# A two-layer diffusion backbone on eight cores: attention units taken in pairs, norm steps and sums moved in the issue order

## The chip, the cores and the metric

The kernel runs on the 8 cores of one Trainium2 chip. Each core takes 4 of 32 context sequences and 1 of 8 latent samples; no core needs another's data. The metric is the device time in microseconds of the slowest core. Five queues matter: TensorE (PE; its weight loads are PEld), VectorE (DVE), ScalarE (ACT), GpSimd (POOL, which also issues the weight transfers) and SyncE (SP, transfers of activations).

## The reference

Two layers over context tokens (1024 per core, "h=0") and latent tokens (1024 per core, "h=1"). Layer 0 is a Fourier mixer beside grouped-query attention, layer 1 a short gated convolution; each is followed by a ConvFFN. Everything is modulated, and every sub-layer ends in a post-norm:

```python
def conv_mixer(h, w_in, conv_w, w_out):
    bg, cg, xin = jnp.split(h @ w_in, 3, axis=-1)
    return (bg * conv3_centred(cg * xin, conv_w)) @ w_out

def block_attention(q, k, v):     # latents: 1024 queries, 1024 + 512 keys, 8 heads of 64, 2 KV heads
    s = jnp.einsum('bqkgd,bskd->bkgqs', q, k) * HEAD_DIM ** -0.5
    return jnp.einsum('bkgqs,bskd->bqkgd', jax.nn.softmax(s, axis=-1), v)

def post_norm_residual(x, out, gate, g, b):
    return layer_norm(DEEPNORM_ALPHA * x + gate[:, None, :] * out, g, b)
```

## The kernel before

Activations lie transposed (8 chunks of 128 features by 1024 tokens, fp32) and weights stream through five slots. Each engine has its own program, written out in order by hand; they meet only in semaphores. An engine that waits holds up all that stands behind it in its queue.

**The latents' attention** (TensorE line 767, ScalarE 1040, VectorE 1542) runs over 96 units: 8 blocks (a pair of heads by 512 queries) of 12 key tiles. A unit is two score matmuls of 64 rows by 512 columns (`scores`, in banks 0 and 1 or 2 and 3 by turns), one exponential on ScalarE over 1024 columns (`exponential`), and eight value matmuls of 65 columns (`values_sample`). TensorE issues scores of unit u+2, then the values of unit u, and behind them two matmuls of the context's output projection (`output_part`, 128 in all, up to unit 56, `OUT_END`). The scores' banks are freed by the exponential of two units before. At a block's end VectorE divides by the sums (`normalise`), TensorE transposes (`turn_back`) and VectorE copies back (`put_back`), which frees the value banks. In 16 units TensorE also does 24 small matmuls for layer 1's modulation (`ADA1_AT`); their weights (w_ada) come through the slots.

**The first post-norm** (context, layer 0) lies in the same 96 units. VectorE adds the projection to x (`output_half`), makes squares and sums, then `total_sums`; TensorE averages over features by a matmul with ones (`stats_half`, two halves, both in banks 6 and 7); VectorE makes the variance (`variance_half`), ScalarE the root (`root_first`, line 981, between two exponentials) and VectorE the eight chunks (`normalise_first`, three instructions of 1024 columns each, every third unit). Only then can the context's ConvFFN start.

**The other post-norms** are generators, advanced by `step(norm)` between the instructions of the next stage. On VectorE (line 1351): one step for mean and variance, one for mean times root, then for each chunk d a step "xr" (times the root) and a step "n" (plus the mean term; behind it "out" for chunk d-1, which waits for ScalarE's h(d-1)). So n(d) is step 4+2d. On ScalarE (line 992): a step for the mean's square, one for the root, two empty ones, then for each d a step h(d), which waits for n(d), and an empty one. So h(d) is step 5+2d.

**The mixers** (TensorE line 798, ScalarE 1047, VectorE 1568) run over 8 channels of 128. TensorE makes three parts of 16 matmuls each, in four pairs of banks by turns. ScalarE copies part 1 (xb); VectorE multiplies part 0 by it (u), which frees part 0's banks; ScalarE scales the middle tap (cmid); VectorE adds two taps and multiplies by part 2 (cact). Mixer 0 carries the post-norm of the latents' first ConvFFN, mixer 1 that of the context's gated convolution. Both engines make one step ahead of channel 0 and then three per channel.

**The last projection** goes in blocks of 512, 256 and 256 tokens (line 573). The sums over features of a finished block (`mean_owed`, `squares_owed`) are issued behind chunk 0 of the next block, and wait there for VectorE's `total_sums`; VectorE then carries the finished block's norm through the next block.

Of the kernel before, what the change touches and what calls it, by code (L numbers as in the profile page):

```python
# [145 lines left out]
def place_loads(known):  # L146

    slot, before, busy = {}, {}, {}
    for i, (name, done) in enumerate(LOADS):
        if i < NSLOT or known is None:  # L150
            n = i % NSLOT
        else:
# [9 lines left out]
FILL_AT = {0: ("tr", 6), 2: ("ch", 0, 0), 3: ("ch", 0, 1), 5: ("ch", 1, 0), 6: ("ch", 1, 1), 8: ("ch", 2, 0),  # L162
           9: ("ch", 2, 1), 11: ("ch", 3, 0), 12: ("ch", 3, 1), 14: ("tr", 7), 15: ("mod",)}
UNITS = 96
ADA1_AT = {6: 0, 14: 1, 22: 2, 30: 3, 38: 4, 46: 5, 52: 6, 56: 7, 60: 8, 62: 9, 64: 10, 68: 11, 72: 12, 74: 13, 78: 14,
           85: 15}


# [44 lines left out]
def emit(known):  # L213
# [106 lines left out]
    def bank(b, n=512):  # L320
        return PSall[:, b * 512:b * 512 + n]
# [71 lines left out]
    def tensor_program(pe):  # L393
# [179 lines left out]
        def project(l, h, which, nK, late):  # L573

            nonlocal owed
            for b, (t0, n) in enumerate(blocks_of(l, h, which)):
                if (l, h, which, b) == LAST + (0,):
                    first_two()
                if (l, which) == (1, "mix"):
                    first_two_mix(h)  # L580
                for d in range(8):
                    if ((l, h, which, b) == LAST + (0,) or (l, which) == (1, "mix")) and d < 2:
                        continue
                    if n <= 512:
                        claim([d % 4], ("z", l, h, which, b, d))
                    else:
                        claim([2 * (d % 2), 2 * (d % 2) + 1], ("z", l, h, which, b, d))
                    out = pr_out(l, h, which, d, n)
                    m = min(n, 512)
                    if which == "mix":  # L590
                        name, w0 = ("wo", l, h, d // 2), 1024 * (d % 2)
                    else:
                        name, w0 = ("dn", l, h, d), 0
                    w = wslot(*name)
                    pe.wait_ge("w", *name)
                    tail = late if d == 0 else 0
                    for k0, k1 in ((0, nK - tail), (nK - tail, nK)):
                        for t in range(0, n, m):
                            for kc in range(k0, k1):
                                if which == "ffn":  # L600
                                    pe.wait_ge("act", l, h, kc)
                                    src = actT
                                elif l == 1:
                                    pe.wait_ge("cact", h, kc)
                                    src = actT
                                else:
                                    if kc < 4:
                                        pe.wait_ge("fo", h, kc, 0)
                                        pe.wait_ge("fo", h, kc, 1)
                                    else:  # L610
                                        for jb, (j, _, _, _) in enumerate(jobs_of(h)):
                                            if j == kc - 4:
                                                pe.wait_ge("attn", h, jb)
                                    src = hh[h]
                                ins = mm(out[:, t:t + m], w[:, w0 + 128 * kc:w0 + 128 * kc + 128],
                                         src[:, kc, t0 + t:t0 + t + m], start=kc == 0, stop=kc == nK - 1)
                    ins.then_inc(*C.inc("pe_done", "pr", l, h, which, b, d))
                    mean_owed()
                    squares_owed()
                    if d == 7:  # L620
                        owed = (l, h, which, b)

# [144 lines left out]
        def attention_sample():  # L767

            scores(1, 0, 0)
            scores(1, 1, 1)  # L770
            for u in range(UNITS):
                if u + 2 < UNITS and (u == 1 or u % 12 != 1):
                    scores(1, u + 2, u % 2)
                g0, g1, g2 = OUT_SPAN[u]
                if u % 12 == 0:
                    jb = u // 12
                    output_part(g0, g1)
                    if 0 < jb < 6:
                        turn_back(1, jb - 1)
                    output_part(g1, g2)  # L780
                    if jb > 0:
                        scores(1, u + 3, (u + 1) % 2)
                    claim([value_bank(jb), value_bank(jb) + 1], ("attn", 1, jb))
                    raw = 0
                    values_sample(u)
                else:
                    values_sample(u)
                    output_part(g0, g2)
                if u in ADA1_AT:
                    ada_mms(1, ADA1_AT[u], bank(value_bank(u // 12))[:, 300 + 6 * raw:306 + 6 * raw], False)  # L790
                    raw += 1
                if u >= 72 and u % 12 == 3:
                    turn_back(1, u // 12 - 1)
                if u in (OUT_END + 5, OUT_END + 8):
                    stats_half(0 if u == OUT_END + 5 else 1)
            turn_back(1, 7)

        def mixer_conv(h):
# [54 lines left out]
    def scalar_program(act):  # L853
# [186 lines left out]
        def attention_sample():  # L1040

            for u in range(UNITS):
                exponential(1, u)
                if u == OUT_END + 10:
                    root_first()

        def mixer_conv(h, norm):
            step(norm)
            for c in range(8):
                u, y = conv[2 * (c % 3)], conv[2 * (c % 3) + 1]  # L1050
                act.wait_ge("wc", h, c, 1)
                for ev in ring.next(c % 3, ("cact", h, c)) + summed:
                    act.wait_ge(*ev)
                activate(y, pair(wc_pair(c, 1)), AF.Copy).then_inc(*C.inc("act_done", "xb", h, c))
                act.wait_ge("u", h, c)
                activate(y, u, AF.Identity, scale=vslice("convc", 8 + c, 1)).then_inc(*C.inc("act_done", "cmid", h, c))
                for _ in range(3):
                    step(norm)
            drain(norm)

# [57 lines left out]
    def vector_program(dve):  # L1118
# [423 lines left out]
        def attention_sample():  # L1542

            for u in range(UNITS):
                if u % 12 == 0 and 0 < u < 72:
                    put_back(1, u // 12 - 1)
                if u >= 72 and u % 12 == 4:
                    put_back(1, u // 12 - 1)
                for d in range(8):
                    if u == OUT_DONE[d, 0] + 1:  # L1550
                        output_half(d, 0)
# [4 lines left out]
                            output_sum(d)  # L1556
                if u == OUT_END + 3:
                    total_sums(0, 0, "mix", 0, 0, T)
                if u in (OUT_END + 6, OUT_END + 9):
                    variance_half(0 if u == OUT_END + 6 else 1)  # L1560
                at = u - OUT_END - 11
                if at >= 0 and at % 3 == 0 and at // 3 < 8:
                    normalise_first(at // 3)
                if u % 12 == 11:
                    normalise(1, u // 12)
            put_back(1, 7)

        def mixer_conv(h, norm):
            step(norm)
            for c in range(8):  # L1570
# [13 lines left out]
                dve.wait_ge("ctap2", h, c)  # L1584
                dve.wait_ge("wc", h, c, 2)
                tt(actT[:, c, :], pair(wc_pair(c, 2)), y, ALU.mult).then_inc(*C.inc("dve_done", "cact", h, c))
                for _ in range(2 if c > 0 else 3):
                    step(norm)
            drain(norm)

# [394 lines left out]
```

## Time and profile before

| what | value |
|---|---|
| runs of the kernel before (3) | 1527.47, 1670.93, 1789.79 us; median 1670.93 us |
| profiled execution | 1525.2 us; span of the slowest core 1523.6 us |
| spans of the eight cores | 1518.8 to 1523.6 us |
| mean granted TensorE clock | 0.974 to 0.978 |
| TensorE busy | 1425.9 us, 94% |
| VectorE busy | 1057.3 us, 69% |
| ScalarE busy | 655.4 us, 43% |
| GpSimd busy | 487.2 us, 32% |

Busy time is the share of the span in which an engine ran an instruction; it is a mean over stages with different limits. A timeline row gives the start and the length of a group of like instructions, then, in brackets, how long the engine stood idle ahead of it and who released it. Line 404 is the helper that issues matmuls, 862 the one for activations, 1120, 1123, 1126 and 1129 those for VectorE; such rows are told apart by their tiles (out<-in): `x` in the attention also holds the exponentials' output, `convr` the work tiles, `actr` the gated products.

A row of stretches gives the stretch, its length, each engine's busy time with its instructions, the granted clock as a share of 2.4 GHz (0.50 is 1.2 GHz), the DMA share and GB/s.

### The profile page before, as it was taken

How to read it: one execution, taken by the hardware profiler on the slowest of the kernel's cores; microseconds unless marked ns; L12 is line 12 of the kernel's file. 1: busy time of each engine (PE TensorE's matmuls, PEld its weight loads, DVE VectorE, ACT ScalarE, POOL GpSimd, SP SyncE). 2: the span in 40 equal slices, each digit the busy share in tenths (PEclk: the TensorE clock that was granted, in tenths of full speed). 3: DMA queues.
4: the chain of work that ended last, by engine and by line, in shares of the span. 5: the costliest groups of instructions: out<-in, count | busy, mean ns of one | idle time of the engine just before them, and what ended most of it. 6: DMA issues, size and time to landing. Idle time of an engine off the chain costs nothing.

```text
span 1523.6 us, 22245 instructions; the slowest of 8 cores (1518.8 to 1523.6 us)
## 1 busy us (share of the span) xinstructions
PE 1425.9 (94%) x8322; PEld 683.5 (45%) x8322; DVE 1057.3 (69%) x1127; ACT 655.4 (43%) x730; POOL 487.2 (32%) x385
## 2 busy tenths in 40 slices
PE   1789789889999999999999999999999999999996
PEld 0345444444444444444444444444444444444465
DVE  0267744588777697999524977977998525999557
ACT  0344578774444333555312423424555313444324
POOL 1135403203444432444331004005344332354322
PEclk9999889889999999999999999999999999999998
DMA  9967637976444533444544335334444533579202
GB/s 192 241 141 114 100 57 127 145 147 125 83 71 83 100 66 56 82 71 77 103 78 73 71 63 98 62 57 77 75 79 79 96 66 65 109 136 187 45 29 83
DMA packets 39769, 145.03 MB, mean 95 GB/s; under 512 B 5360, under 2 KB 9968, under 8 KB 39408
## 3 DMA queue, kind: packets, MB, share of 16 engines
q0 software_dynamic: 29584, 122.57, 47.2%
q1 hardware_dynamic: 10080, 21.05, 4.6%
q8 instruction: 68, 1.11, 0.3%
q14 instruction: 37, 0.30, 0.1%
HBM read 252.52 MB, written 9.44 MB: 172 GB/s over the span
## 4 chain that ended last, share of the span: by engine, by line
PE 85%; DVE 6%; DMA 4%; ACT 3%; issue 2%; POOL 0%; DVEq 0%; ACTq 0%; POOLq 0%
PE psall L404 84%; DMA slot<-w_ada 3%; DVE convr L1120 2%; DVE x L1120 1%; ACT convr L862 1%; DMA slot<-w_qkv 1%; ACT x L862 1%; DVE convr L1243 0%; DVE h L1126 0%; DVE x L1123 0%; DVE h L1129 0%; PE psall L711 0%; ACT rstd L862 0%; DVE x L1129 0%; ACT actr L862 0%
## 5 line engine op out<-in xcount | busy, mean ns | idle before, releaser
L404 PE MATMUL psall<-h,slot 128*128 128x512 bf16 x3840 | 843.5, 380 | 0.4 <-issue 0.4
L404 PEld LDWEIGHTS psall<-h,slot 128*128 128x128 bf16 x3840 | 372.0, 98 | 441.7 <-issue 3.8
L1123 DVE SCALAR_TENSOR_TENSOR convr<-psall,vec,convr 128x1023 f32<-128x1023 f32 (+1 forms) x352 | 447.2, 1280 | 70.0 <-ACT convr L862 51.1
L862 ACT ACTIVATE convr<-psall,vec 128x1024 f32<-128x1024 f32 x176 | 196.0, 1114 | 295.4 <-POOL actr L1675 152.3
L404 PE MATMUL psall<-actr,slot 128*128 128x512 bf16 (+1 forms) x1378 | 294.5, 376 | 2.4 <-DVE x L1123 2.4
L1123 DVE SCALAR_TENSOR_TENSOR x<-psall,dv,x 128x1024 f32<-128x1024 f32 (+2 forms) x88 | 86.9, 991 | 207.9 <-PE psall L404 207.8
L1675 POOL TENSOR_TENSOR actr<-convr 128x1024 bf16<-128x1024 f32 x88 | 208.4, 2368 | 26.5 <-ACT convr L862 23.0
L404 PEld LDWEIGHTS psall<-actr,slot 128*128 128x128 bf16 x1378 | 134.7, 98 | 160.8 <-issue 3.4
L862 ACT ACTIVATE convr<-x 128x1024 f32<-128x1024 f32 (+2 forms) x72 | 62.2, 866 | 265.2 <-DVE x L1123 256.7
L1657 POOL DMA_DIRECT2D slot<-w_up x88 | 51.3, 583 | 384.2 <-PE psall L404 373.9
L1120 DVE TENSOR_TENSOR x<-x,rstd 128x1024 f32<-128x1024 f32 (+2 forms) x160 | 168.0, 1068 | 3.0 <-ACT rstd L862 0.5
L1733 POOL TENSOR_TENSOR convr<-convr 128x1024 f32<-128x1024 f32 (+2 forms) x60 | 125.1, 2085 | 115.3 <-ACT convr L862 101.9
L862 ACT ACTIVATE x<-psall,negb 128x1024 bf16<-128x1024 f32 x112 | 120.7, 1116 | 21.7 <-PE psall L404 21.3
L862 ACT ACTIVATE convr<-convr 128x1024 f32<-128x1024 f32 (+1 forms) x120 | 99.3, 827 | 16.9 <-DVE convr L1123 15.2
L404 PE MATMUL psall<-slot,h 128*128 128x512 bf16 (+1 forms) x384 | 80.3, 366 | 15.3 <-DMA slot<-w_f 7.2
L404 PE MATMUL psall<-x 128*128 128x65 bf16 (+1 forms) x960 | 77.1, 248 | 9.4 <-ACT x L862 8.9
L862 ACT ACTIVATE convr<-psall 128x640 f32<-128x640 f32 (+2 forms) x56 | 39.2, 731 | 93.0 <-PE psall L404 77.4
L1120 DVE TENSOR_TENSOR convr<-convr,x 128x1024 f32<-128x1024 f32 (+5 forms) x60 | 62.9, 1048 | 6.6 <-DVE x L1123 2.0
L404 PEld LDWEIGHTS psall<-x 128*128 128x128 bf16 (+1 forms) x960 | 40.6, 101 | 59.6 <-issue 58.0
L862 ACT ACTIVATE h<-x,dv 128x1024 bf16<-128x1024 f32 x40 | 49.3, 1232 | 38.7 <-DVE x L1120 38.7
L404 PEld LDWEIGHTS psall<-slot,h 128*128 128x128 bf16 x384 | 37.7, 101 | 50.9 <-issue 25.6
L404 PE MATMUL psall<-actr,x 128*128 128x256 bf16 (+2 forms) x458 | 56.1, 281 | 0.1
(84 smaller groups left out, 749.2 us busy)
## 6 DMA issues: line engine op xcount, KB each, us to landing
slot<-w_up POOLq DMA_DIRECT2D x88, 512.0 KB, 5.6
slot<-w_ada POOLq DMA_DIRECT2D x32, 768.0 KB, 10.6
slot<-w_down POOLq DMA_DIRECT2D x25, 704.0 KB, 7.2
slot<-w_conv POOLq DMA_DIRECT2D x16, 768.0 KB, 7.5
x<-xT SPq DMA_DIRECT2D x16, 512.0 KB, 13.8
slot<-w_out POOLq DMA_DIRECT2D x16, 512.0 KB, 5.6
yT<-x SPq DMA_DIRECT2D x8, 512.0 KB, 5.7
x<-w_down POOLq DMA_DIRECT2D x5, 704.0 KB, 14.4
```

The source lines that it names most:

```text
L404: return pe.e.matmul(*a, **k)
L862: return act.e.activation(out=out, in_=in_, func=func, scale=scale, bias=bias)
L1120: return dve.e.tensor_tensor(out=out, in0=in0, in1=in1, op=op)
L1123: return dve.e.scalar_tensor_tensor(out=out, in0=in0, scalar=scalar, in1=in1, op0=op0, op1=op1)
L1657: pool.e.dma_start(out=slots[SLOT_OF[name]][:, 0:n], in_=src).then_inc(*C.inc("slot%d_in" % SLOT_OF[name], "w", *name))
L1675: return pool.e.tensor_tensor(out=out, in0=in0, in1=in1, op=ALU.mult)
L1733: pool.e.tensor_tensor(out=sacc[:, 0:n], in0=zsq[0][:, 0:n] if d == 1 else sacc[:, 0:n], in1=zsq[d % 2][:, 0:n], op=ALU.add).then_inc(*C.i ...
```

## The change

Five edits; the program computes the same.

1. TensorE's attention loop takes two units at a time: scores of u+2 and u+3, then values of u and u+1, then the projection matmuls and w_ada matmuls of both. Two w_ada groups move from units 22 and 46 to 20 and 44. The transposes of the last blocks come two units behind a block's end.
2. VectorE's `normalise` at a block's end comes ahead of that unit's projection work and of everything of the post-norm.
3. The second half of the sums comes at `OUT_END`+9 (it was 8), its variance at +10 (9), the root behind exponential +13 (10), `normalise_first` from +14 on (11).
4. In the mixers ScalarE makes four norm steps per channel in place of three, and VectorE one before the taps and three behind cact (two before, except in channel 0).
5. In the last projection's blocks of 256, the sums owed are issued behind chunk 1 in place of chunk 0.

```diff
-ADA1_AT = {6: 0, 14: 1, 22: 2, 30: 3, 38: 4, 46: 5, 52: 6, ...
+ADA1_AT = {6: 0, 14: 1, 20: 2, 30: 3, 38: 4, 44: 5, 52: 6, ...
 # TensorE, project
-                    mean_owed()
-                    squares_owed()
+                    if n > 256 or d > 0:
+                        mean_owed()
+                        squares_owed()
 # TensorE, attention_sample
-            for u in range(UNITS):
-                if u + 2 < UNITS and (u == 1 or u % 12 != 1):
-                    scores(1, u + 2, u % 2)
-                g0, g1, g2 = OUT_SPAN[u]
+            for u in range(0, UNITS, 2):
+                if u + 2 < UNITS:
+                    scores(1, u + 2, 0)
+                    scores(1, u + 3, 1)
                 if u % 12 == 0:
                     jb = u // 12
+                    g0, g1, g2 = OUT_SPAN[u]
                     output_part(g0, g1)
                     if 0 < jb < 6:
                         turn_back(1, jb - 1)
                     output_part(g1, g2)
-                    if jb > 0:
-                        scores(1, u + 3, (u + 1) % 2)
                     claim([value_bank(jb), value_bank(jb) + 1], ("attn", 1, jb))
                     raw = 0
-                    values_sample(u)
-                else:
-                    values_sample(u)
-                    output_part(g0, g2)
-                if u in ADA1_AT:
-                    ada_mms(...)
-                    raw += 1
-                if u >= 72 and u % 12 == 3:
+                values_sample(u)
+                values_sample(u + 1)
+                if u >= 72 and u % 12 == 2:
                     turn_back(1, u // 12 - 1)
-                if u in (OUT_END + 5, OUT_END + 8):
-                    stats_half(0 if u == OUT_END + 5 else 1)
+                for v in (u, u + 1):
+                    if v % 12 != 0:
+                        output_part(OUT_SPAN[v][0], OUT_SPAN[v][2])
+                    if v in ADA1_AT:
+                        ada_mms(...)
+                        raw += 1
+                    if v in (OUT_END + 5, OUT_END + 9):
+                        stats_half(0 if v == OUT_END + 5 else 1)
 # ScalarE, attention_sample
-                if u == OUT_END + 10:
+                if u == OUT_END + 13:
                     root_first()
 # ScalarE, mixer_conv
-                for _ in range(3):
+                for _ in range(4):
                     step(norm)
 # VectorE, attention_sample
+                if u % 12 == 11:
+                    normalise(1, u // 12)
                 ...
-                if u in (OUT_END + 6, OUT_END + 9):
+                if u in (OUT_END + 6, OUT_END + 10):
                     variance_half(0 if u == OUT_END + 6 else 1)
-                at = u - OUT_END - 11
+                at = u - OUT_END - 14
                 if at >= 0 and at % 3 == 0 and at // 3 < 8:
                     normalise_first(at // 3)
-                if u % 12 == 11:
-                    normalise(1, u // 12)
 # VectorE, mixer_conv
-                for _ in range(2 if c > 0 else 3):
+                for _ in range(3):
                     step(norm)
```

## Rows read from the trace of the kernel before

**Rows 1.** The page: chain that ended last, share of the span by engine
```profile
PE 85%; DVE 6%; DMA 4%; ACT 3%; issue 2%; POOL 0%; DVEq 0%; ACTq 0%; POOLq 0%
```

**Rows 2.** TensorE's waits from 340 us on: total us, times, longest
```profile
PE psall L404 <- DVE convr L1120: 4.2, 3, 2.6
PE psall L404 <- DVE x L1123: 2.4, 2, 1.2
```

**Rows 3.** Timeline, TensorE, one unit: start us, us, instructions, [idle before <-releaser]
```profile
212.36 0.39 PE L404 MATMUL psall<-x 64*128 64x512 bf16 x2
212.68 0.41 PE L404 MATMUL psall<-x 128*128 128x65 bf16 x8
212.94 0.59 PE L404 MATMUL psall<-h,slot 128*128 128x512 bf16 x2
213.46 0.39 PE L404 MATMUL psall<-x 64*128 64x512 bf16 x2
```

**Rows 4.** Timeline, ScalarE's exponentials, and the scores that wait for one
```profile
212.85 1.11 ACT L862 ACTIVATE x<-psall,negb 128x1024 bf16<-128x1024 f32 x1
...
282.27 4.13 ACT L862 ACTIVATE x<-psall,negb 128x1024 bf16<-128x1024 f32 x4 [0.56 <-PE psall L404]
283.53 0.39 PE L404 MATMUL psall<-x 64*128 64x512 bf16 x2 [0.34 <-ACT x L862]
```

**Rows 5.** Timeline, TensorE, ScalarE and VectorE around the first post-norm
```profile
286.94 0.38 PE L711 MATMUL psall<-cbfs,convr 128*128 128x128 bf16 x4 [2.00 <-DVE convr L1120]
...
298.41 1.15 ACT L862 ACTIVATE rstd<-rstd,epsln 128x1024 f32<-128x1024 f32 x1 [3.32 <-DVE rstd L1123]
300.88 1.23 DVE L1120 TENSOR_TENSOR rstd<-rstd 128x1024 f32<-128x1024 f32 x1 [2.56 <-ACT rstd L862]
...
331.62 0.81 DVE L1126 TENSOR_SCALAR h<-x,dv 128x1024 bf16<-128x1024 f32 x1
```

**Rows 6.** Timeline, VectorE, first mixer, channels 0 and 1
```profile
838.83 2.55 DVE L1120 TENSOR_TENSOR x<-x,rstd 128x1024 f32<-128x1024 f32 x2
841.50 1.23 DVE L1120 TENSOR_TENSOR convr<-psall,convr 128x1024 f32<-128x1024 f32 x1
...
844.07 2.67 DVE L1123 SCALAR_TENSOR_TENSOR convr<-convr,vec 128x1020 f32<-128x1020 f32 x2 [0.21 <-ACT convr L862]
846.91 1.23 DVE L1120 TENSOR_TENSOR actr<-psall,convr 128x1024 bf16<-128x1024 f32 x1 [0.17 <-DVE convr L1123]
848.05 1.21 DVE L1120 TENSOR_TENSOR x<-x,rstd 128x1024 f32<-128x1024 f32 x1
...
849.91 1.22 DVE L1120 TENSOR_TENSOR x<-x,rstd 128x1024 f32<-128x1024 f32 x1
851.86 1.23 DVE L1120 TENSOR_TENSOR convr<-psall,convr 128x1024 f32<-128x1024 f32 x1 [0.73 <-ACT convr L862]
```

**Rows 7.** Timeline, ScalarE, the same stretch
```profile
849.36 1.24 ACT L862 ACTIVATE h<-x,dv 128x1024 bf16<-128x1024 f32 x1 [4.26 <-DVE x L1120]
```

**Rows 8.** Timeline, TensorE, the matmuls of both mixers
```profile
828.03 77.86 PE L404 MATMUL psall<-h,slot 128*128 128x512 bf16 x360
...
940.77 77.86 PE L404 MATMUL psall<-h,slot 128*128 128x512 bf16 x360
```

**Rows 9.** Timeline, TensorE; then stretches: length, busy PE PEld DVE ACT POOL, clock, DMA
```profile
1486.89 2.56 PE L404 MATMUL psall<-actr,h 128*128 128x256 bf16 x22
1492.07 0.60 PE L404 MATMUL psall<-convr,cbfs 128*128 128x256 bf16 x2 [2.61 <-DVE convr L1120]
1492.51 4.23 PE L404 MATMUL psall<-actr,h 128*128 128x256 bf16 x22
...
1480.00:1489.50 9.50, 9.46 (x87) 8.22 (x85) 9.19 (x16) 4.96 (x8) 3.56 (x4) 1.00 0.37 140
...
1493.00:1496.30 3.30, 3.30 (x17) 2.38 (x16) 1.85 (x5) 1.16 (x3) 0.00 (x0) 0.50 0.01 2
1496.30:1511.00 14.70, 14.70 (x136) 13.06 (x134) 11.59 (x25) 6.88 (x14) 4.93 (x6) 1.00 0.22 72
```

More of the change, by code:

```diff
@@ L164 @@
 UNITS = 96
-ADA1_AT = {6: 0, 14: 1, 22: 2, 30: 3, 38: 4, 46: 5, 52: 6, 56: 7, 60: 8, 62: 9, 64: 10, 68: 11, 72: 12, 74: 13, 78: 14,
+ADA1_AT = {6: 0, 14: 1, 20: 2, 30: 3, 38: 4, 44: 5, 52: 6, 56: 7, 60: 8, 62: 9, 64: 10, 68: 11, 72: 12, 74: 13, 78: 14,
            85: 15}
@@ L780, in attention_sample @@
                     output_part(g1, g2)
-                    if jb > 0:
-                        scores(1, u + 3, (u + 1) % 2)
                     claim([value_bank(jb), value_bank(jb) + 1], ("attn", 1, jb))
                     raw = 0
-                    values_sample(u)
-                else:
-                    values_sample(u)
-                    output_part(g0, g2)
-                if u in ADA1_AT:
-                    ada_mms(1, ADA1_AT[u], bank(value_bank(u // 12))[:, 300 + 6 * raw:306 + 6 * raw], False)
-                    raw += 1
-                if u >= 72 and u % 12 == 3:
-                    turn_back(1, u // 12 - 1)
-                if u in (OUT_END + 5, OUT_END + 8):
-                    stats_half(0 if u == OUT_END + 5 else 1)
+                values_sample(u)
+                values_sample(u + 1)
+                if u >= 72 and u % 12 == 2:
+                    turn_back(1, u // 12 - 1)
+                for v in (u, u + 1):
+                    if v % 12 != 0:
+                        output_part(OUT_SPAN[v][0], OUT_SPAN[v][2])
+                    if v in ADA1_AT:
+                        ada_mms(1, ADA1_AT[v], bank(value_bank(v // 12))[:, 300 + 6 * raw:306 + 6 * raw], False)
+                        raw += 1
+                    if v in (OUT_END + 5, OUT_END + 9):
+                        stats_half(0 if v == OUT_END + 5 else 1)
             turn_back(1, 7)
```

## The prediction

> **What bounds the kernel now.** I read the chain that ended last first: 85% of it is TensorE [rows 1]. Then TensorE's waits, cut at the end of the latents' attention: from 340 to 1523 us it waits for VectorE for 4.2 and 2.4 us, 6.6 us in all [rows 2]. So outside of the attention there is almost nothing to win, and whatever holds TensorE up there is paid in full. Then the timelines of the four places that the change touches: the attention (204 to 335 us), the two mixers (822 to 906 and 935 to 1019 us), and the last projection (from 1447 us).
>
> **Attention, steady units.** A unit is 1.10 us from scores to scores [rows 3]: the two score matmuls to the first value matmul 0.32 us, eight value matmuls 0.26, the first projection matmul 0.21, the second to the next scores 0.31. A 512-column matmul streams in 0.21 us (the two projection matmuls take 0.59 us, one 0.38), and the two score matmuls run side by side in one such time, so the change from 64-row to 128-row work costs 0.11 us and the change back 0.10. In pairs, one of each goes: TensorE's own work in a pair falls from 2.20 to 2.00 us. The Trainium skill's page "TensorEngine Tiling (Array Packing)", Key Properties, says that a change of tiling mode drains TensorE; the trace agrees with 0.1 us each way.
>
> But ScalarE needs an exponential per unit, 1.00 us apart at the closest [rows 4], so 2.00 per pair too, and the pair tightens the loop between them. Scores u+3 now wait for exponential u+1, and scores u+4 stand behind two values and four projection matmuls. From the start of exponential u+1: 1.26 to scores u+3 (282.27 to 283.53), 1.79 (2.00 less one 0.21) to scores u+4, 0.49 to its exponential (212.36 to 212.85), 1.00 to the next one: 4.54 us for two pairs, 2.27 per pair. That is 0.07 more than now, about 2 us over 28 pairs. Against it, four of seven boundaries lose the extra scores group, and the early normalise lets transposes start sooner. I hold the first 56 units to be even, with a gain of 1 us at most.
>
> **The first post-norm and normalise.** At 286.94 TensorE had waited 2.00 us for the normalised values: VectorE did both total sums first [rows 5]. With normalise first this wait goes, but put_back still stands behind the same two 1.14 us sums, and the claim of the value banks waits for it: it moves rather than goes. ScalarE waited 3.32 us at 298.41 for the variance, inside the unit loop. The root now comes three exponentials later and the second half of the sums one unit later: three exponentials (3.0 us) and one w_ada group fill most of that wait. The root is then ready some 2.5 us earlier than 300.88: half a microsecond to one from each of the boundary, the first units, and the filled wait. From there VectorE sets the end: eight normalise_first of about 3.35 us, 26.8 us, with two or three attention blocks' normalise between them, end now at 332.4 (from 300.88); the work is the same, and what ScalarE wins beyond 2.5 us is waited away again on the last transposes. So **-2.5 us**, between -6 (the whole wait and the boundary) and +1 (the loop's 2 us, nothing else). The moved w_ada matmuls and their transfers (POOL's queue) cost nothing: their slots are refilled a unit later, and TensorE's waits after the attention name no transfer [rows 2].
>
> **Mixers' norm steps: the decisive part.** VectorE takes 10.36 us per channel (u of channel 1 at 841.50, of channel 2 at 851.86), TensorE's pace of 3.45 us per part (360 matmuls in 77.86 us) [rows 6, 8], and has 0.7 us to spare. The change takes four steps per channel instead of three on both engines. Steps alternate, xr (1.14) and n with out (1.86), 1.5 us on average. That alone would be a lag of 0.8 us per channel. But ScalarE's queue matters more. Its steps h(d) stand ahead of the next xb copy. With three steps, VectorE had another step left when it had done n (849.91), and worked through it while ScalarE did h (849.36, right behind n) and the xb copy [rows 7]. With four, the counts on the two engines meet: ScalarE's last step of channel c is h(2c) (its step 5+4c), and it needs n(2c), which is VectorE's last step (4+4c) before u(c+1), which needs xb(c+1), which stands behind h(2c). Nothing is left for VectorE to do meanwhile. A channel is then:
>
> u to taps 2.57 (841.50 to 844.07), taps to cact 2.84, cact to step 1.14, n and out 1.86, xr 1.14, and n to the next u 3.81 (848.05 to 851.86, through h and xb) = 13.36 us, 3.00 more than 10.36. The first channel: n(0) starts at 839.97 (1.14 behind 838.83), so u(1) comes at 843.78 and not 841.50, 2.28 late. u(2), u(3), u(4) are 5.28, 8.28, 11.28 late; after the 18 norm steps (channel 4) VectorE is ahead of TensorE again.
>
> TensorE may be four parts ahead: part 1 of channel c+1 takes the banks that u(c) frees. u(2) ends at 851.86+1.23 = 853.09, and TensorE reaches part 1 of channel 3, eight and a half parts behind 828.03, at 857.4. That is 4.1 us of slack after 0.17 for the semaphore. 11.28 less 4.1 leaves 7.2, and with the finish of u(4) some 7.5 us. Mixer 1 has the same pace (360 matmuls in 77.86 us [rows 8]) and the same code: **+15.0 us** for both. Bounds 6.5 and 8.5 each: a shorter or longer n-to-u path by 0.3 us in four channels.
>
> In such stalls the clock may fall. After 2.61 us of waiting at the end [rows 9] the granted clock was 0.50 (1.2 GHz) for 3.3 us, and 22 matmuls took 4.23 us where 2.56 is usual: 1.67 us. The mixers' stalls come in two waits of about 3 us and one of 1.4. While VectorE paces, a slower TensorE costs nothing; after the last stall it costs 1.7. Between 0 and 3.4 for both: I take **+1.7**.
>
> **Last sums later.** Of the last projection's blocks, only those 256 wide are touched. TensorE stands 2.61 us at 1492.07 for block 1's sums. VectorE is 9.19 of 9.50 us busy ahead of it [rows 9]: it is late, TensorE isn't early. With block 0's sums one chunk later (22 matmuls, 2.4 us), VectorE starts block 0's norm 2.4 us later, sits idle meanwhile, and hands over block 1's sums 2.4 us later, while TensorE has filled 2.4 us with one more chunk. Gain for loss: **-0.3 us**, between -2.4 (VectorE catches up) and +1.
>
> **Sum.** 15.0 + 1.7 - 2.5 - 0.3 = +13.9 us on the profiled execution's 1525.2 us: 1539.1, as a span 1523.6 + 13.9 = 1537.5 us. The shown median of 1670.93 is 9.6% over that execution and the lowest run, 1527.47, is 0.15% over it; nothing in the trace accounts for the rest, so the forecast is for an execution like the profiled one.
>
> **Rivals.**
> *The banks absorb it (not slower).* If h(2c) didn't hold xb back, VectorE's lag would be 0.8 us in each of four channels, 3.4 us at most, under the 4.1 us of slack, and TensorE would never wait. It decides where the lag stays under 4.1. Then 1525.2 - 2.5 - 0.3 = 1522.4. For it: ScalarE is idle for 4.26 us before h(1). Against it: the idle time is spent waiting for VectorE. 11%.
> *Attention at TensorE's pace.* By the rule of the page named above, taken alone, every switch removed comes back. In this kernel: 47 pairs by 0.21 us, 9.9 us instead of 2.5, and 1531.7. For it: exponentials stand 1.10 us apart now where 1.00 is their own pace [rows 3, 4]. Against it: the loop of 2.27 us, and VectorE's 27 us behind the root. 6%.
> *The clock stays down in the mixers.* If the waits held the clock at 0.5 through the four stalled channels, their 12 parts of 3.45 us would take 6.9 each, 20.7 us per channel against 13.36: 29 us more in each mixer. A third of that, 20 us for both, gives about 1559. Against it: clock 1.00 in the tail 3.3 us after such a wait [rows 9]. 5%.
>
> **Chances.** The forecast 78%. Range 1521 to 1552: it takes in the first rival at its low end, since that is the error I find easiest to make, and at the high end both mixers' upper bounds (+2.0), the clock's (+1.7) and attention's (+3.5) with some more of the clock. The forecast's own range is 1530 to 1548. Over 2% is about what a measurement of this kernel can tell, 30 us: faster (under 1495) 1%, within 94%, slower (over 1556) 5%.
>
> **What would show it.** Right: u(c) to u(c+1) on VectorE in the mixers 13.4 us for channels 1 to 3 with some 2 us idle ahead of each u, released by ScalarE; TensorE waiting 7 to 8 us per mixer where it waits for nothing now; mixers' TensorE time from 84 to 92 us. In attention, units of 1.13 us and no pair under 2.2, the end of the attention at 332 to 333 us. At the end, two waits of TensorE in place of one. Wrong: mixers with TensorE unbroken, the attention ending before 330 us or after 336, or a tail shorter by over 2 us.

## The result, and the profile after

| | before | after |
|---|---|---|
| median of the executions | 1527.5 us (2) | 1538.6 us (4: 1538.07 to 1541.20) |
| ratio, 95% interval | | 1.0079 (1.0062 to 1.0097) |
| profiled execution; span of the slowest core | 1525.2; 1523.6 us | 1538.07; 1536.5 us |
| mean span of the eight cores in it | 1521.0 us | 1534.2 us |

In some executions one die runs at a lower granted clock and the time is 1560 to 1790 us, as in the shown median of before (1670.93 us) and in every execution of the first group of experiments, and all figures here leave such dies out.

The changed kernel is 0.8% slower: 12.9 us on the slowest core of the profiled executions, 11.1 us by the medians. That is less than the 2% which the forecast took as the limit, but the interval leaves out 1. The page of after: the busy line, and the chain that ended last by engine.

```profile
PE 1423.4 (93%) x8322; PEld 683.9 (45%) x8322; DVE 1057.7 (69%) x1127; ACT 650.8 (42%) x730; POOL 490.0 (32%) x385
...
PE 77%; DVE 10%; ACT 5%; DMA 4%; issue 4%; POOL 0%; DVEq 0%; ACTq 0%; POOLq 0%
```

TensorE's busy time hardly moved (1425.9 us before), while its share of the chain fell from the 85% of [rows 1] to 77%, and VectorE's rose from 6 to 10%. TensorE's waits from 340 us on (total us, times, longest), which answer to [rows 2]:

```profile
PE psall L404 <- DVE convr L1121: 12.2, 8, 2.8
PE psall L404 <- DVE x L1124: 3.5, 4, 1.2
```

The waits for `convr` went from three, 4.2 us, to eight, 12.2 us. To say where, I cut TensorE's timeline on every core at the places where its matmuls change from one stage to the next, and took the mean over the eight cores, from each version's profiled execution:

| us, mean of 8 cores | before | after |
|---|---|---|
| latents' attention, first scores to ConvFFN | 132.13 | 131.27 |
| first ConvFFN, up to its projection | 180.09 | 181.31 |
| mixer 0; mixer 1 | 83.75; 83.75 | 90.98; 91.01 |
| last projection to the end | 94.36 | 92.56 |
| every other stage behind the attention, each | | within 0.01 |

-0.9 + 1.2 + 14.5 - 1.8 = +13.0 us; the mean span rose by 13.2.

**The mixers.** Timeline of TensorE through mixer 0 in after, core 3 (start, length, instructions, [idle before <-releaser]); it answers to [rows 8]:

```profile
829.02 29.52 PE L404 MATMUL psall<-h,slot 128*128 128x512 bf16 x136
859.39 10.52 PE L404 MATMUL psall<-h,slot 128*128 128x512 bf16 x48 [0.86 <-DVE convr L1121]
872.70 12.16 PE L404 MATMUL psall<-h,slot 128*128 128x512 bf16 x48 [2.79 <-DVE convr L1121]
886.00 27.79 PE L404 MATMUL psall<-h,slot 128*128 128x512 bf16 x128 [1.15 <-DVE convr L1121]
913.63 7.07 PE L404 MATMUL psall<-actr,slot 128*128 128x512 bf16 x32
```

The 360 matmuls stood in one row of 77.86 us; now VectorE breaks them three times, for 0.86, 2.79 and 1.15 us, and they take 84.6 (829.02 to 913.63). Mixer 1 shows 0.87, 2.79 and 1.26. VectorE and then ScalarE in the same stretch, as in [rows 6, 7]:

```profile
844.72 1.23 DVE L1121 TENSOR_TENSOR convr<-psall,convr 128x1024 f32<-128x1024 f32 x1 [2.35 <-PE psall L404]
...
853.12 2.55 DVE L1121 TENSOR_TENSOR x<-x,rstd 128x1024 f32<-128x1024 f32 x2
855.59 0.81 DVE L1127 TENSOR_SCALAR x<-x,vec 128x1024 f32<-128x1024 f32 x1
858.02 1.23 DVE L1121 TENSOR_TENSOR convr<-psall,convr 128x1024 f32<-128x1024 f32 x1 [1.62 <-ACT convr L863]
...
871.33 1.23 DVE L1121 TENSOR_TENSOR convr<-psall,convr 128x1024 f32<-128x1024 f32 x1 [1.62 <-ACT convr L863]
```

```profile
855.77 1.24 ACT L863 ACTIVATE h<-x,dv 128x1024 bf16<-128x1024 f32 x1 [1.94 <-DVE x L1121]
856.92 1.00 ACT L863 ACTIVATE convr<-psall 128x1024 f32<-128x1024 f32 x1
```

From u to u is 13.30 us (844.72, 858.02) and 13.31 (to 871.33), not 10.36. VectorE ends n at 855.67 (the second of the two at 853.12) and "out", the last instruction of its step, at 856.40. ScalarE starts h(2c) at 855.77, right behind n, and only behind that xb at 856.92, which takes 1.00 us; VectorE stands idle for 1.62 us ahead of u, released by ScalarE. (The row at 844.72 names TensorE, but there too ScalarE's xb copy was the last to end, at 844.61.)

Stretches of that mixer (length, busy PE, PEld, DVE, ACT, POOL, granted clock, DMA share, GB/s):

```profile
859.39:872.70 13.31, 10.52 (x48) 4.62 (x49) 11.09 (x11) 4.55 (x5) 0.53 (x1) 1.00 0.40 73
872.70:886.00 13.30, 12.16 (x48) 5.02 (x49) 11.15 (x11) 4.54 (x5) 0.53 (x1) 0.87 0.20 34
```

Behind the wait of 2.79 us the granted clock fell: 0.87 of full speed on the mean, and 48 matmuls took 12.16 us instead of 10.52. The next wait was shorter by as much, 1.15 us for 2.79, because VectorE sets the pace there. It went so in 12 of the 16 mixers (two on each of eight cores). In the other four (mixer 0 of cores 6 and 7, mixer 1 of cores 1 and 2) the clock held behind the second wait and fell behind the third, and the 128 matmuls took 29.14 to 29.22 us for 27.79. Those four mixers take 92.0 to 92.1 us in all, the twelve others 90.6 to 90.7.

**Attention.** TensorE at seven places, as in [rows 3, 5]:

```profile
216.03 1.19 PE L404 MATMUL psall<-x 64*128 64x512 bf16 x20
...
220.57 0.62 PE L404 MATMUL psall<-x 64*128 64x512 bf16 x4
...
235.10 0.74 PE L404 MATMUL psall<-scT,slot 128*128 128x2 bf16 x24 [2.48 <-DMA slot<-w_ada]
...
242.28 0.64 PE L404 MATMUL psall<-x 128*128 128x65 bf16 x16 [1.28 <-DVE h L1130]
...
289.10 1.04 PE L404 MATMUL psall<-x 128*128 128x65 bf16 x16 [2.01 <-DVE h L1130]
...
335.07 0.59 PE L712 MATMUL psall<-cbfs,convr 128*128 128x128 bf16 x4 [3.02 <-DVE convr L1121]
335.45 182.07 PE L404 MATMUL psall<-h,slot 128*128 128x512 bf16 x832
```

Two pairs take 4.54 us (216.03 to 220.57). At 235.10 TensorE waits 2.48 us for the weights of the w_ada group that moved to unit 20; cores 0, 3, 4 and 6 wait 2.3 to 2.7 us there, the others 0.4 to 0.9; in before, with the group at unit 22, no core waits over 0.3 us for it. At 242.28 and 289.10 it waits for `put_back`. At 335.07 it waits 3.02 us for the last block's values, where before it was 1.33; and the 832 matmuls of the ConvFFN then take 182.07 us, where before the same core had:

```profile
332.64 0.38 PE L711 MATMUL psall<-cbfs,convr 128*128 128x128 bf16 x4 [1.33 <-DVE convr L1120]
332.86 179.74 PE L404 MATMUL psall<-h,slot 128*128 128x512 bf16 x832
```

The 2.33 us between these two is the clock. The same core from 334 to 340 us, of after and then of before:

```profile
334.00:340.00 6.00, 4.93 (x15) 2.07 (x16) 4.29 (x26) 0.00 (x0) 0.00 (x0) 0.50 0.90 271
340.00:350.00 10.00, 10.00 (x47) 4.50 (x46) 6.22 (x6) 3.81 (x4) 0.53 (x1) 0.99 0.94 309
```

```profile
334.00:340.00 6.00, 6.00 (x30) 2.70 (x29) 4.79 (x22) 1.11 (x1) 0.00 (x0) 1.00 0.95 264
```

Before, the ConvFFN took 179.35 to 179.58 us on five cores and 180.6 to 181.3 on three (core 0 of these shows clock 0.50 from 336 to 339 us). After, all eight cores take 180.8 to 181.9.

**The end.** TensorE in the last projection, which answers to [rows 9]:

```profile
1502.03 2.56 PE L404 MATMUL psall<-actr,h 128*128 128x256 bf16 x22 [0.33 <-DVE x L1124]
1505.29 2.56 PE L404 MATMUL psall<-actr,h 128*128 128x256 bf16 x22 [0.70 <-DVE x L1124]
1508.85 0.60 PE L404 MATMUL psall<-convr,cbfs 128*128 128x256 bf16 x2 [1.00 <-DVE convr L1121]
```

And the stretches there, columns as above:

```profile
1499.00:1509.00 10.00, 7.98 (x70) 6.44 (x68) 9.51 (x18) 5.51 (x10) 3.96 (x4) 1.00 0.41 154
1509.00:1512.60 3.60, 3.53 (x33) 3.08 (x33) 3.21 (x10) 1.56 (x4) 0.00 (x0) 1.00 0.01 2
```

The one wait of 2.61 us is now three of 0.33, 0.70 and 1.00 us, with a chunk of 2.56 us between one and the next, and the granted clock is 1.00 in both stretches. The chunk of 4.23 us is gone.

### The profile page after: what moved, and what is told of

It is laid out like the page before. It is cut to its first block, busy times and chain, and to the rows that moved or that the text cites. A ratio compares the mean times of both kernels' runs of the same rounds, so it can differ in the third digit from the quotient of the medians.

```text
span 1536.5 us, 22244 instructions; the slowest of 8 cores (1530.3 to 1536.5 us)
## 1 busy us (share of the span) xinstructions
PE 1423.4 (93%) x8322; PEld 683.9 (45%) x8322; DVE 1057.7 (69%) x1127; ACT 650.8 (42%) x730; POOL 490.0 (32%) x385
## 4 chain that ended last, share of the span: by engine, by line
PE 77%; DVE 10%; ACT 5%; DMA 4%; issue 4%; POOL 0%; DVEq 0%; ACTq 0%; POOLq 0%
PE psall L404 77%; DVE x L1121 3%; DMA slot<-w_ada 3%; DVE convr L1121 2%; ACT convr L863 2%; ACT x L863 2%; DMA slot<-w_qkv 1%; DVE convr L1124 1%; DVE x L1124 1%; DVE actr L1121 1%; DVE convr L1244 0%; DVE x L1127 0%; DVE h L1127 0%; DVE h L1130 0%; DVE x L1130 0%
## 5 line engine op out<-in xcount | busy, mean ns | idle before, releaser
L863 ACT ACTIVATE x<-psall,negb 128x1024 bf16<-128x1024 f32 x112 | 116.4, 1116 | 29.2 <-PE psall L404 29.1
L404 PE MATMUL psall<-x 128*128 128x65 bf16 (+1 forms) x960 | 69.8, 248 | 17.7 <-ACT x L863 14.0
```

Of the source, the lines that this page charges most:

```text
L404: return pe.e.matmul(*a, **k)
L863: return act.e.activation(out=out, in_=in_, func=func, scale=scale, bias=bias)
```

## The experiments

The base of the later ones, called "the base" below, is the changed kernel with the mixers' steps as before, and the third w_ada group six units later than after has it. Figures "mean span" are means over cores and executions of a version; their standard errors are 0.3 to 0.6 us in the first group (the next three sections, but for the run that is repeated), 0.14 to 0.36 in the others. In the first group the kernel before stands at 1522.9 us.

### The mixers' steps alone, and all but them

```diff
 # the kernel before, with these alone          # and the changed kernel with these undone
 # ScalarE, mixer_conv
-                for _ in range(3):
+                for _ in range(4):
 # VectorE, mixer_conv
-                for _ in range(2 if c > 0 else 3):
+                for _ in range(3):
```

> The kernel before with only the mixers' norm steps changed (four per channel on ScalarE and VectorE). If the step order in the mixers is the whole loss: each mixer's matmuls (first part to the first matmul of the projection) take 90.7 us where they take 83.75, so +13.9 us and 1539 us, ratio 1.009. If the loss needs the other edits too (another slot order, a lower clock): under 1530 us, ratio under 1.003.

> The changed kernel with the mixers' steps back at three. Theory: 1538.1 - 13.9 = 1524.2 us, ratio 0.999 to 1.000, because attention and the end give little on the slowest core. Rival (attention's gain is real on all cores, forecast -2.5 and -0.3): 1522.4 us, ratio 0.998. Both mixers at 83.75 us in either case.

Measured: alone 1535.6 us, **+12.7**; undone 1520.7 us, **-2.2** against before. The first was run again on another chip:

> The kernel before with the mixers' four steps alone, for an interval on an undisturbed chip: 1539 us, ratio 1.0085 to 1.0095, mixers 90.7 to 91.0 us each.

Ratio 1.0088 (1.0073 to 1.0103), mean span +13.5 us; mixers 90.98 and 90.85 us, attention 132.26, first ConvFFN 180.29. So these two lines are the whole loss, and what is left of the change is a small gain. TensorE in mixer 0 of this run, core 5:

```profile
858.67 10.52 PE L404 MATMUL psall<-h,slot 128*128 128x512 bf16 x48 [0.84 <-DVE convr L1120]
871.97 10.52 PE L404 MATMUL psall<-h,slot 128*128 128x512 bf16 x48 [2.78 <-DVE convr L1120]
885.27 29.15 PE L404 MATMUL psall<-h,slot 128*128 128x512 bf16 x128 [2.78 <-DVE convr L1120]
```

Here the clock held behind the second wait and fell behind the third, where VectorE no longer sets the pace: 128 matmuls in 29.15 us for the 27.79 of core 3 in after, 1.36 us that nothing hides. Of the 16 mixers of this run the clock fell behind the second wait in nine, behind the third in three, and in four, on cores 2 and 4, not at all.

### Four steps on both engines, but the copy goes first

The count of steps stays four; on ScalarE one of them goes behind the xb copy of the next channel, so that h(2c) no longer stands ahead of it.

```diff
 # the changed kernel; ScalarE, mixer_conv, behind the xb copy of channel c
+                if c > 0:
+                    step(norm)
 # and at the channel's end
-                for _ in range(4):
+                for _ in range(3):
```

> The changed kernel, four norm steps per channel on both engines, but ScalarE makes the fourth behind the next channel's xb copy instead of ahead of it (channel 0: three). The work on every engine is the same. Theory (ScalarE's queue: h(2c) holds xb(c+1) back): VectorE's channel falls from 13.3 to some 11.2 us, its lag stays at 3.4 us, under the 4.1 us of slack, TensorE doesn't wait in the mixers, 1524.2 us, ratio 1.000. Rival (VectorE simply has 1.5 us more to do per channel, the order on ScalarE is beside the point): mixers stay at 90.7 us, 1538 us, ratio 1.008.

Measured: 1520.2 us, -2.7 against before. Both mixers are back at 83.75 us. Core 0: TensorE, ScalarE, VectorE.

```profile
824.19 77.86 PE L404 MATMUL psall<-h,slot 128*128 128x512 bf16 x360
```

```profile
858.26 1.00 ACT L863 ACTIVATE convr<-psall 128x1024 f32<-128x1024 f32 x1
860.30 1.24 ACT L863 ACTIVATE h<-x,dv 128x1024 bf16<-128x1024 f32 x1 [1.03 <-DVE x L1123]
```

```profile
849.26 1.22 DVE L1123 TENSOR_TENSOR convr<-psall,convr 128x1024 f32<-128x1024 f32 x1
...
860.85 1.22 DVE L1123 TENSOR_TENSOR convr<-psall,convr 128x1024 f32<-128x1024 f32 x1
```

VectorE does the same four steps and takes 11.59 us per channel (849.26 to 860.85), with no idle time ahead of u, because xb (858.26) is done 1.6 us before u and h comes behind it (860.30). It falls 1.23 us behind TensorE's 10.36 in each channel from u(1) on; u(4), at 872.43, is 3.7 us late, still under the 4.1 us of slack, and the banks absorb it. The extra step on VectorE costs nothing here; h(2c) ahead of the copy was the whole loss.

### The w_ada group later

```diff
-ADA1_AT = {6: 0, 14: 1, 20: 2, 30: 3, ...
+ADA1_AT = {6: 0, 14: 1, 26: 2, 30: 3, ...
```

It starts from the changed kernel with the mixers' steps undone.

> As the changed kernel with the mixers' steps at three, and the third w_ada group at unit 26 instead of 20. Theory (at unit 20 TensorE stands in front of a transfer that GpSimd issues late and that lands at 235 us, 2.5 us on four of eight cores): that wait goes, the attention is 129.5 us on all cores, the slowest core gains about 2 us: 1522 us, ratio 0.998. Rival (the wait is made up for later, since VectorE's norm sets the attention's end): no difference from the kernel with three steps, 1524 us.

Measured: 1519.2 us, -3.7 against before and 1.6 (standard error 0.7) under the version without this edit. The attention takes 130.9 us on the mean of cores 0 to 3 for 131.6 (129.5 on all cores was expected), and in the base on all eight 129.8 for the 131.27 of after. Without this edit TensorE waits for these weights on each of cores 0 to 3, 0.5 to 2.6 us; with it none of them waits over 0.3 us, nor does any of the eight of the base. In after the four cores with the long wait take 131.8 to 133.6 us, the other four 128.2 to 131.2. That the group costs something at unit 20 is shown. Unit 22, where before had it, was not tried in pairs: its matmuls would stand behind the values of unit 23, for which the bank's reader waits.

### The other edits, undone one by one

Each is the base with one edit undone. The base itself and two of them stood in one group, the others in another.

> The base of the last runs once more (mixers at three steps, third w_ada group at unit 26), to stand beside the others on one chip. 3.7 us under the kernel before in mean span: ratio 0.997 to 0.998.

> Base for this and the next three: the changed kernel with three norm steps in the mixers and the third w_ada group at unit 26 (1519.2 us mean span of a core, 3.7 under the kernel before). Here the early normalise alone is undone. Theory (the early normalise turns a 2.5 us wait of the transposes at units 24 and 60 into a wait of 1.3 and 2.0 us for the value banks): the first 56 units 1.1 us longer, the root 2 us later, the attention 2 us longer, mean span 1521.2. Rival (the wait only changes its name): no difference.

> Base with the post-norm's places as in the kernel before (second half of the sums at +8, root behind exponential +10, normalise_first from +11). Theory (VectorE's 32 us behind the root set the end of the attention, and the root can't come before its variance): units 56 to 69 go from 19.7 back to some 24.4 us, and the stretch behind them from 36.1 to some 33, so only 0.5 to 1 us is lost, mean span 1519.9. Rival (the filled wait of ScalarE is the gain, as forecast): 2.5 to 3 us lost, 1522.

> Base with TensorE's attention loop unit by unit again (w_ada back at units 22 and 46); the early normalise, the later root and the later sums stay. Theory (the pair saves TensorE 0.2 us of mode changes, but the loop through ScalarE gives 0.07 us back and more): first 56 units 74 to 75 us as with pairs, and in units 56 to 69, where the w_ada groups make TensorE the bound, about 1 us more: 1 to 2 us slower than base. Rival (pairs cost in the first 56 units what the early normalise saves there, since the late-normalise run had 77.6 us there against 74.3 before): first 56 units 72.5 us and 1.5 us faster than base.

> Base with the last projection's sums behind chunk 0 again. Theory: the single 2.6 us wait at block 2 comes back and with it the stretch of 3.3 us at 1.2 GHz, in which a chunk takes 4.2 instead of 2.6 us: from the last projection to the end 94.4 us instead of 92.6 to 92.9, mean span 1520.9. Rival (forecast: gain for loss): 0.3 us.

```diff
 # late normalise: VectorE's normalise(1, u // 12) at u % 12 == 11 behind normalise_first again
 # earlier root: OUT_END + 9, 13, 10, 14 back to 8, 10, 9, 11
 # unit by unit: TensorE's attention loop of the kernel before, w_ada groups at 22 and 46
 # sums behind chunk 0
-                    if n > 256 or d > 0:
-                        mean_owed()
-                        squares_owed()
+                    mean_owed()
+                    squares_owed()
```

| version | ratio to before (95%) | attention | first ConvFFN | end |
|---|---|---|---|---|
| before | 1 | 132.13 | 180.09 | 94.36 |
| base | 0.9978 (0.9968 to 0.9987) | 129.82 | 181.15 | 92.85 |
| late normalise | 0.9995 (0.9986 to 1.0004) | 134.17 | 181.00 | 92.48 |
| earlier root (cores 4 to 7) | 0.9999 (0.9989 to 1.0010) | 133.15 | 181.38 | 92.84 |
| unit by unit | 0.9991 (0.9981 to 1.0001) | 133.00 | 181.37 | 92.52 |
| sums behind chunk 0 | 0.9984 (0.9975 to 0.9994) | 129.94 | 181.13 | 94.39 |

Between ScalarE's exponentials of unit 0, 56 and 69 and the ConvFFN, mean us of the same cores:

| version | 0 to 56 | 56 to 69 | 69 to the ConvFFN |
|---|---|---|---|
| before | 73.58 | 24.29 | 33.56 |
| after | 75.13 | 19.20 | 36.25 |
| base | 73.71 | 19.09 | 36.33 |
| late normalise | 76.69 | 20.16 | 36.61 |
| earlier root (cores 4 to 7) | 73.91 | 24.64 | 33.90 |
| unit by unit | 75.40 | 20.18 | 36.72 |

Each of the three edits of the attention, undone alone, costs 3.2 to 4.4 us of attention, though all three together bring only 2.3. They need each other. In mean spans the base is 3.4 us under before, late normalise 0.2, the earlier root 0.0, unit by unit 0.5, sums behind chunk 0 1.4; so undoing them costs 3.2, 3.4, 2.9 and 2.0 us. That is more than was expected for the first and the third. Of the earlier root I had held that it loses 1 us at most; that theory fell, and the rival with 2.5 to 3 us was near. Late normalise: TensorE's waits from 200 to 340 us (total, times, longest), of it and then of the base:

```profile
PE psall L712 <- DVE convr L1121: 8.5, 3, 3.8
```

```profile
PE psall L712 <- DVE convr L1121: 3.5, 1, 3.5
PE psall L404 <- DVE h L1130: 3.4, 2, 1.8
```

With normalise late the transposes wait three times, 8.5 us in all; with it early once, at the very end. ScalarE at the first post-norm, with the earlier root and in the base:

```profile
295.72 1.15 ACT L863 ACTIVATE rstd<-rstd,epsln 128x1024 f32<-128x1024 f32 x1 [4.18 <-DVE rstd L1124]
```

```profile
297.02 1.15 ACT L863 ACTIVATE rstd<-rstd,epsln 128x1024 f32<-128x1024 f32 x1
```

With the root three exponentials earlier in the queue, ScalarE stands idle for 4.18 us before it; in the base it does not wait. Yet the root is no sooner done: VectorE goes on from it 97.5 us behind the attention's start, 97.0 in the base, and needs 31.4 and 31.2 us for its eight chunks. What differs is what ScalarE and TensorE have left when VectorE is done: from the end of VectorE's last chunk to the ConvFFN it is 4.3 us with the earlier root, 2.9 before, 1.65 in the base. For the units taken one by one no single wait stands out. They lose 1.7 us up to unit 56, where the rival had expected them to win 1.5, and 1.1 from there to 69, as expected; whether this is the changes of mode is not shown. The first ConvFFN takes 181 us in all of these, with the earlier root too, where the last transposes wait no longer than before (TensorE, core 4):

```profile
333.73 0.38 PE L712 MATMUL psall<-cbfs,convr 128*128 128x128 bf16 x4 [1.33 <-DVE convr L1121]
```

The sums behind chunk 0 (core 0, TensorE):

```profile
1489.90 0.71 PE L404 MATMUL psall<-convr,cbfs 128*128 128x256 bf16 x2 [2.60 <-DVE convr L1120]
1490.40 4.06 PE L404 MATMUL psall<-actr,h 128*128 128x256 bf16 x22
```

The wait of 2.60 us and the slow chunk (4.06 us) are both back, and the end takes 94.39 us.

The second run of the mixers' steps alone also has its sums behind chunk 0, and it parts the wait from the clock. On all eight cores TensorE waits 2.24 to 2.27 us; on cores 0, 3 and 6 the slow chunk follows, on the other five it does not. Core 0, then core 2:

```profile
1504.79 0.61 PE L404 MATMUL psall<-convr,cbfs 128*128 128x256 bf16 x2 [2.26 <-DVE convr L1120]
1505.24 4.23 PE L404 MATMUL psall<-actr,h 128*128 128x256 bf16 x22
```

```profile
1500.43 0.61 PE L404 MATMUL psall<-convr,cbfs 128*128 128x256 bf16 x2 [2.27 <-DVE convr L1120]
1500.88 2.56 PE L404 MATMUL psall<-actr,h 128*128 128x256 bf16 x22
```

The end takes 94.2 us on the three cores and 92.5 on the five, which is what it takes in after (92.56). So what the later sums win is the clock; where it holds, they win nothing.

### Total sums one unit later

The claim of the value banks at unit 60 waits for `put_back`, which stands behind the two total sums on VectorE.

```diff
 # the base; VectorE, attention_sample
-                if u == OUT_END + 3:
+                if u == OUT_END + 4:
                     total_sums(0, 0, "mix", 0, 0, T)
```

> Base with VectorE's total_sums one unit later, behind the put_back of block 4. Theory: TensorE's 2.0 us wait for the value banks at unit 60 goes, but the sums come 0.5 us later, so the root is 0.8 us earlier and the attention 0.8 us shorter: mean span 1518.4. Rival (VectorE's variance is what ScalarE waits for anyway): no difference.

> Base with total_sums behind put_back, beside base on one chip: 0.8 us faster than base if the bank wait at unit 60 is on the path to the root; the same if not.

Measured: 0.9974 (0.9963 to 0.9984), and beside the base 0.9965 (0.9951 to 0.9978) to the base's 0.9978. TensorE at that claim, in the base and in this one (core 4 of both):

```profile
287.09 1.04 PE L404 MATMUL psall<-x 128*128 128x65 bf16 x16 [1.57 <-DVE h L1130]
```

```profile
283.73 0.64 PE L404 MATMUL psall<-x 128*128 128x65 bf16 x16 [0.68 <-DVE h L1130]
...
286.00 0.59 PE L404 MATMUL psall<-convr,cbfs 128*128 128x512 bf16 x1 [0.76 <-DVE convr L1121]
```

The wait goes from 1.57 to 0.68 us, and 0.76 us stand anew at the sums: nearly an exchange. The attention takes 129.88 and 130.00 us in two executions, for 129.82, and no other stage moved. On the chip of the base the mean span is 0.6 us (standard error 0.3) under the base's, which the two intervals don't separate; on the other chip it is 3.1 us under before, less than the base's 3.4. A gain is not shown. It is the fastest version run, 1521.2 us beside 1526.7 before on the same chip, but most of that is the base's.

## Why the prediction was right or wrong

The forecast was set against the profiled execution, and there the total held: +12.9 us on the slowest core for +13.9, 1538.6 us for 1539.1. It was nearer than its terms deserve. On the mean of the cores the attention came out 1.6 us worse than its term and the ConvFFN, for which there was none, 1.2 worse; the mixers with their clock came out 2.2 better and the end 1.5: 13.9 + 2.8 - 3.7 = 13.0. The steps that failed are these: the w_ada group's transfer, put at nothing, cost some 1.5 us; the clock behind the attention had no term and cost 1.2; the last sums at -0.3 were -1.8; and the two parts of the mixers were both sized too high.

**Right: the mixers' mechanism.** The period of 13.36 us measured 13.30, VectorE waited 1.62 us ahead of u and was released by ScalarE, and leaving h(2c) behind the copy took the whole loss away with the count of steps untouched. The lag of 11.28 us at u(4) was 11.05: u(1) comes 15.70 us behind the start of the matmuls (844.72 behind 829.02), 13.47 before, and each channel adds 2.94. The size was somewhat high: +13.8 us for the +15.0 of the waits, 6.9 in each mixer, which is 11.05 less the 4.1 of slack; the 0.3 added for the finish of u(4) didn't come. The first rival, that the banks absorb the lag, had its condition right too: without h(2c) in the way the lag stayed under the slack and TensorE never waited. The 0.8 us of lag that it named is 1.2.

**Mis-sized: "after the last stall it costs 1.7", taken for one mixer of two.** It was +0.7 us. In 12 of 16 mixers the clock fell behind the second wait, and VectorE's pace hid the loss (1.64 us on core 3). In four it fell behind the third and cost 1.4 us, which is 0.7 for the two mixers of a core on the mean. The bounds 0 to 3.4 held; the value should have stayed nearer the lower one, since only the last stall is uncovered.

**Wrong: "The moved w_ada matmuls and their transfers (POOL's queue) cost nothing".** The waits from 340 us on, on which this rested, lie behind the place. Two units earlier, TensorE waits 2.3 to 2.7 us for the third group's weights on four cores and 0.4 to 0.9 on the others, and moving the group later brought 1.6 us. A matmul that moves ahead in the queue needs a look at when its transfer lands, in that stretch.

**Wrong in place: "The root is then ready some 2.5 us earlier than 300.88", and "-2.5 us".** From the attention's start VectorE went on from the root later, at 98.51 us for 96.84, and in the base at 96.98. The gain lies behind it, in two parts. The first: VectorE's eight chunks took 31.15 us for 32.42, where the forecast had "the work is the same". On seven of eight cores of before VectorE waited in them 0.95 us for TensorE's transposes, and 0.46 us at one more place; in after it waits there for neither (core 3 of before):

```profile
311.60 0.42 DVE L1129 COPY h<-psall 128x512 bf16<-128x512 bf16 x1 [0.95 <-PE psall L711]
```

The second: from VectorE's last chunk to the ConvFFN it is 1.62 us instead of 2.86. I put this down to the three exponentials more that were done before the root, as with the earlier root it is 4.3. So +1.7 - 1.3 - 1.2 is the -0.9 us measured, with the w_ada wait in it, and in the base -2.3, which is the size forecast. The loop of the pairs was right at 4.54 us, and so was that the first 56 units come out even (73.71 us in the base for 73.58) and that the wait for `normalise` moves to `put_back` (1.28 and 2.01 us) rather than goes. The Trainium skill's page "TensorEngine Tiling (Array Packing)", Key Properties, has the drain at every change of mode. At 0.21 us a pair the first 28 pairs would win 5.9 us by it; undoing them lost 1.7, and the rival built on it (1531.7 us) fell.

**Missed: the clock behind the attention.** The sum had no term for the ConvFFN. In after, TensorE waits longer for the last transposes (3.02 us for 1.33 on core 3), the granted clock goes to 0.50, and the ConvFFN's first matmuls run at 1.2 GHz up to 340 us: +1.2 us on the mean, which is more than the 0.9 that the attention had won. The base gives back 1.1 of its 2.3 in the same place. With any of the attention's edits the ConvFFN takes 180.6 us or more on every core of every version (means 181.0 to 181.6). Without them it does so on 8 of 20 cores and takes 179.4 to 179.6 on the other 12. That the matmuls are slow by the clock is shown; that the longer wait is the cause is not, since with the earlier root, and on core 6 of after, the last wait was 1.33 us, as before, and the ConvFFN still took 181.05 and 180.96 us. What in the attention decides it stays open.

**Mis-sized: the last sums, "Gain for loss: -0.3 us".** It was -1.8 us. The count of waiting was nearly right: 2.61 us became 2.03 in three pieces. What was left out is the clock again. The forecast had the price in hand (1.67 us for the slow chunk, [rows 9]) and used it for the mixers, but did not ask whether it would go away here. 0.58 us less waiting and 1.67 us less at 1.2 GHz are 2.25; two more waits take back some 0.14 us each (48 matmuls behind a wait in 10.52 us, 10.38 at the unbroken rate of [rows 8]), which leaves 2.0 for the 1.8 measured. Undoing the edit brought wait and slow chunk back, and where the clock held with the sums behind chunk 0 the end took 92.5 us, as in after: nearly all of the 1.8 is the clock.

## What to carry to other kernels

When two engines advance the same generator in lockstep, count the steps on both and look at which step stands directly ahead of the next copy or hand-over in each queue: here one step ahead of a copy cost 3 us a channel, and behind it nothing. Price a stall of TensorE by its length and by what the clock does behind it, and ask of every edit both whether it makes a wait long and whether it cuts one into pieces. Edits that look independent may only pay together: undone singly, each of three cost more than all of them had brought.

## What the hardware showed that was not expected

The same amount of waiting costs differently by how it lies, and not each time. At the last sums one wait of 2.59 to 2.64 us was followed by a chunk slowed to 3.75 to 4.23 us (2.56 otherwise) on all 16 cores of before and of the run with the edit undone. One of 2.24 to 2.29 us did it on 6 of 12 cores in the two runs of the mixers' steps alone. Waits of 0.33, 0.70 and 1.00 us with a chunk between them did it on none of the eight cores of after. In mixer 0 a wait of 2.79 us was followed by slower matmuls (12.16 us for 10.52) on one core and one of 2.78 us by none (10.52) on another, where the next did it. Before the change, three of eight cores ran the start of the ConvFFN at the lower clock and five did not, with a last wait of 1.3 us on both kinds.
